# Order of the first expert's fetch behind the router, and of the high parts ahead of layer 1

### What does this kernel compute?

```python
def sandwich_layer(x, cond, P, l, latent):
    ...
    h = rmsnorm(x, gn[0]) * (1 + sc1) + sh1
    y, ctx_out = token_mixers(h, P, l, latent)
    x = x + gt1 * rmsnorm(y, gn[1])
    h = rmsnorm(x, gn[2]) * (1 + sc2) + sh2
    f = swiglu(...) if l % 2 == 0 else moe_swiglu(...)
    x = x + gt2 * rmsnorm(f, gn[3])

def moe_swiglu(h, w_router, wg, wu, wd):
    logits = (h @ w_router).astype(F32)
    top_v, top_i = lax.top_k(logits, TOP_K)
    wts = jax.nn.softmax(top_v, axis=-1)
    combine = jnp.sum(jax.nn.one_hot(top_i, N_EXPERTS, dtype=F32) * wts[..., None], axis=-2)
    out = jnp.zeros_like(h)
    for e in range(N_EXPERTS):
        out = out + combine[..., e:e + 1] * swiglu(h, wg[e], wu[e], wd[e])
    return out
```

### What does the change do?

On VectorE, the low parts of the first expert's first two units go ahead of the router's copies. The copy of `pos` goes right behind the mask, and then comes the first `fetch`; the weights, the clearing of `f_acc` (now in two halves) and the table of second blocks go behind it, through a new argument `between` of `experts`. ScalarE's exponential for the weights goes there too. At the start of layer 1, ScalarE makes one high part ahead of the squares and two behind them, instead of three ahead.

```diff
-        rt_v = steps("router_dve", ... "mk", "d", "x1", "rc", "w2", "a1", "a2", "cmb", "pos", "acc", ...
+        rt_v = steps("router_dve", ... "mk", "pos", "d", "x1", "rc", "w2", "a1", "a2", "cmb", ("acc", 2), ...
...
-        def experts(eng, fetch, body, back):
+        def experts(eng, fetch, body, back, between=lambda: None):
...
             for f in (3, 4, 5, 6):
                 fetch(0, 0, 0, f)
+            between()
             at_(0, 0, u_moe, 0, prev=False)
...
                 if l:
-                    for n in range(WRING):
+                    high(act, up)
+                ss_(l, 0, lambda g: xt[:, g, :], x_there)
+                if l:
+                    for n in range(1, WRING):
                         high(act, up + n)
-                ss_(l, 0, lambda g: xt[:, g, :], x_there)
-                if l == 0:
+                else:
                     first_high(0)
...
-                    act.wait_ge(rt_v.sem, rt_v.at("d"))
-                    ort.inc(AC(rcol[3], rcol[2], ACT.Exp), "ex")
+                    def second_weight():
+                        act.wait_ge(rt_v.sem, rt_v.at("d"))
+                        ort.inc(AC(rcol[3], rcol[2], ACT.Exp), "ex")
...
-                    experts(act, fetch, body, back)
+                    experts(act, fetch, body, back, second_weight)
...
+                    low(dve, u_moe)
+                    low(dve, u_moe + 1)
                     dve.wait_ge(rt_p.sem, rt_p.at("lp"))
                     r(CP(lgp, ps[:, 0, 0:G * P]), "lp")
...
                     r(TT(mk, f1, f2, ALU.add), "mk")
-                    r(TT(dd, m2, m1, ALU.subtract), "d")
-                    dve.wait_ge(rt_a.sem, rt_a.at("ex"))
-                    (x1, rc, w2, a1, a2, cmb)
                     dve.wait_ge(rt_p.sem, rt_p.at("pos"))
                     r(CP(pos, ps[:, 1, 0:24]), "pos")
-                    r(dve.memset(f_acc, 0.0), "acc")
-                    (ov, cum, ovi, eq0, id0, ... n, tab)
+
+                    def weights_and_counts():
+                        r(TT(dd, m2, m1, ALU.subtract), "d")
+                        dve.wait_ge(rt_a.sem, rt_a.at("ex"))
+                        (x1, rc, w2, a1, a2, cmb)
+                        for g in range(G):
+                            r(dve.memset(f_acc[:, g], 0.0), "acc")
+                        (ov, cum, ovi, eq0, id0, ... n, tab)
...
                                 for x in range(4):
-                                    low(dve, n + x, r)
+                                    if not (isinstance(i, int) and i == 0 and f == 0 and x < 2):
+                                        low(dve, n + x, r)
...
-                    experts(dve, fetch, body, back)
+                    experts(dve, fetch, body, back, weights_and_counts)
```

More of the change, by code:

```diff
@@ L386, in program @@
         rt_v = steps("router_dve", 1, ["lp", "lg", "m1", "e1", ("c1", 2), "f1", "l2", "m2", "e2", ("c2", 2), "f2",
-                                       "mk", "d", "x1", "rc", "w2", "a1", "a2", "cmb", "pos", "acc",
+                                       "mk", "pos", "d", "x1", "rc", "w2", "a1", "a2", "cmb", ("acc", 2),
                                        "ov", "cum", "ovi"] + [x % j for j in range(EXTRA) for x in ("eq%d", "id%d")]
@@ L2184, in _ @@
                     r(TT(mk, f1, f2, ALU.add), "mk")
-                    r(TT(dd, m2, m1, ALU.subtract), "d")
-                    dve.wait_ge(rt_a.sem, rt_a.at("ex"))
[L2187 to L2192, removed]
+                    seen = cut(tokf, 8280, (1,))
@@ L2193, in _ @@
                     dve.wait_ge(rt_p.sem, rt_p.at("pos"))
                     r(CP(pos, ps[:, 1, 0:24]), "pos")
-                    r(dve.memset(f_acc, 0.0), "acc")
[L2198 to L2208, removed]
+                    def weights_and_counts():
+                        r(TT(dd, m2, m1, ALU.subtract), "d")
+                        dve.wait_ge(rt_a.sem, rt_a.at("ex"))
+                        r(TS(x1_, ex, 1.0, None, ALU.add), "x1")
+                        r(dve.reciprocal(rc, x1_), "rc")
+                        r(TT(w2, ex, rc, ALU.mult), "w2")
+                        r(TT(a1, f1, wide(rc), ALU.mult), "a1")
+                        r(TT(a2, f2, wide(w2), ALU.mult), "a2")
+                        r(TT(cmb, a1, a2, ALU.add), "cmb")
+                        for g in range(G):
+                            r(dve.memset(f_acc[:, g], 0.0), "acc")
+                        ov, cum, ovi, eq = (cut(tokf, 8244 + 8 * j, (NEXP,)) for j in range(4))
+                        idf = cut(tokf, 8276, (EXTRA + 1,))
+                        r(TS(ov, pos[:, 16:24], P + 0.5, None, ALU.is_gt), "ov")
+                        r(dve.tensor_tensor_scan(cum, con[:, K_ONE:K_ONE + NEXP], ov, 0.0, ALU.mult, ALU.add), "cum")
+                        r(TT(ovi, ov, con[:, K_IOTA:K_IOTA + NEXP], ALU.mult), "ovi")
+                        for j in range(EXTRA):
+                            r(STT(eq, cum, float(j + 1), ovi, ALU.is_equal, ALU.mult), "eq%d" % j)
+                            r(dve.tensor_reduce(idf[:, j:j + 1], eq, AX_X, ALU.add), "id%d" % j)
+                        r(CP(idf[:, EXTRA:EXTRA + 1], cum[:, NEXP - 1:NEXP]), "n")
+                        r(CP(over_tab[:, :], idf), "tab")
```

### What does the profiler show before the change?

The page is one execution under the profiler, slowest core; times in us unless marked ns, Lnnn a source line. Parts: engine busy times, 40 slices in busy tenths (PEclk is TensorE's granted clock), DMA queues, the critical chain, the costliest instruction groups (busy, mean ns, idle before and its releaser), DMA issues.

```text
span 2207.5 us, 30213 instructions
## 1 busy us (share of the span) xinstructions
PE 2079.7 (94%) x11648; PEld 1753.5 (79%) x11648; DVE 1573.0 (71%) x1581; ACT 1202.8 (54%) x1299; POOL 173.3 (8%) x207
## 2 busy tenths in 40 slices
PE   5999899989997999899996999999999999999996
PEld 2988677768996998687775888888888888888884
DVE  3778355755444777455746888898898888898885
ACT  2544333634334544333634777777777767777773
POOL 2021232000000021223000000000000000000000
PEclk9999999999998999999997999999999999999998
DMA  8645355445553554343352999999999999999993
GB/s 286 195 155 173 130 182 187 154 132 163 186 192 99 158 185 154 126 144 125 126 190 85 378 346 372 354 363 352 352 364 348 357 356 365 351 362 357 360 361 122
DMA packets 254537, 537.79 MB, mean 244 GB/s; under 512 B 9540, under 2 KB 56708, under 8 KB 252356
## 3 DMA queue, kind: packets, MB, share of 16 engines
q1 hardware_dynamic: 250884, 527.16, 68.0%
q0 software_dynamic: 3520, 8.75, 1.2%
HBM read 532.21 MB, written 3.67 MB: 243 GB/s over the span
## 4 chain that ended last, share of the span: by engine, by line
issue 51%; PE 1%; DVE 0%; ACT 0%; POOL 0%; DVEq 0%; POOLq 0%; ACTq 0%
PE ps L1335 0%; PE ps L1343 0%; PE ps L1345 0%; PE ps L1143 0%; ACT dnx L901 0%; POOL small L650 0%; PE ps L1362 0%; ACT dnx L890 0%; DVE xt L1716 0%; DVEq L132 0%; PE ps L1354 0%; DVE dnx L1920 0%; PE ps L1366 0%; PE ps L1391 0%; DVE dnx L1934 0%
## 5 line engine op out<-in xcount | busy, mean ns | idle before, releaser
L451 DVE TENSOR_TENSOR wsp<-ring,wsp 128x2048 fp32r<-128x2048 f32 x341 | 776.9, 2289 | 138.8 <-ACT wsp L446 137.2
L446 ACT ACTIVATE wsp<-ring 128x2048 fp32r<-128x2048 f32 x341 | 650.6, 1915 | 216.0 <-PE ps L1128 215.4
L1125 PE MATMUL ps<-wsp,hT 128*128 128x512 f32 (+1 forms) x3328 | 740.7, 371 | 11.2 <-DVE hT L1691 4.7
L1125 PEld LDWEIGHTS ps<-wsp,hT 128*128 128x128 f32 x3328 | 576.0, 189 | 116.1 <-issue 6.2
L1128 PE MATMUL ps<-wsp,hT 128*128 128x512 f32 (+1 forms) x1664 | 388.7, 367 | 0.1
L1128 PEld LDWEIGHTS ps<-wsp,hT 128*128 128x128 f32 x1664 | 290.1, 189 | 52.4 <-DVE wsp L451 0.5
L1125 PE MATMUL ps<-wsp,fT 128*128 128x512 f32 x1072 | 265.6, 392 | 2.6 <-ACT wsp L446 2.6
L451 DVE TENSOR_TENSOR wsp<-qreg,wsp 128x2048 fp32r<-128x2048 f32 x112 | 252.1, 2287 | 12.6 <-ACT wsp L446 11.9
L1125 PEld LDWEIGHTS ps<-wsp,fT 128*128 128x128 f32 x1072 | 201.9, 189 | 45.2 <-issue 3.4
L446 ACT ACTIVATE wsp<-qreg 128x2048 fp32r<-128x2048 f32 x112 | 212.8, 1916 | 10.8 <-PE ps L1128 10.8
L1920 DVE TENSOR_TENSOR dnx<-ps,dnx 128x512 f32<-128x512 f32 x96 | 66.2, 690 | 109.6 <-PE ps L1345 109.1
(11 more groups left out here) (281 smaller groups left out, 1907.9 us busy)
## 6 DMA issues: line engine op xcount, KB each, us to landing
ring<-in_w_e_up SPq DMA_DIRECT2D x112, 1024.0 KB, 7.4
qreg<-in_w_e_gate SPq DMA_DIRECT2D x110, 1024.0 KB, 6.8
ring<-in_w_e_down SPq DMA_DIRECT2D x110, 1024.0 KB, 7.1
ring<-in_w_in SPq DMA_DIRECT2D x60, 1024.0 KB, 5.3
ring<-in_w_ada SPq DMA_DIRECT2D x48, 1024.0 KB, 5.3
ring<-in_w_ff_gate SPq DMA_DIRECT2D x11, 1024.0 KB, 5.4
ring<-in_w_ff_up SPq DMA_DIRECT2D x11, 1024.0 KB, 5.4
ring<-in_w_ff_down SPq DMA_DIRECT2D x11, 1024.0 KB, 5.5
```

The costliest lines, as they stand in the source:

```text
L446: act.activation(part(u, 0), unit(u), ACT.Copy).then_inc(unit_hi, 1)
L451: dve.tensor_tensor(part(u, 1), unit(u), part(u, 0).bitcast(F32), ALU.subtract).then_inc(unit_lo, 1)
L1125: mm(o, (hi, lo)[x], part(u, 0)[:, c:c + wide], start=(first and x == 0), stop=False)
```

### How fast was the old version?

| | |
|---|---|
| three executions | 2206.27, 2206.95, 2210.33 us |
| profiled execution, its own time | 2209.33 us |
| its span in the trace | 2207.5 us |
| mean granted clock of TensorE | 0.979 |
| TensorE busy | 2079.7 us (94%) |
| VectorE busy | 1573.0 us (71%) |
| ScalarE busy | 1202.8 us (54%) |
| moved by DMA | 537.79 MB, mean 244 GB/s |

### Did it help?

The edit hardly moved the run time (-0.19%).

With the change the kernel took 2203.64 us (median of 20 executions, 2199.02 to 2209.84), beside 2208.06 us for the kernel before (20 executions, 2203.86 to 2213.45). The ratio is 0.9981 with a 95% interval of 0.9973 to 0.9990, so the change saves about 4.2 us, by the interval 2.2 to 6.0. The profiled execution after took 2208.02 us (span 2206.1 us), 4.4 us above its median. Its span against the 2207.5 us of before is therefore no measure of the change; single stretches have to be compared.

What follows compares the result with a forecast made beforehand. At two joints, chains of small VectorE and ScalarE steps set the time with TensorE nearly idle; behind them TensorE sets the pace. Gains of 2.8 + 1.9 = 4.7 us gave 2202.2 us, range 2198.8 to 2205.3.

Steps and rivals of the forecast that it cites:

- Layer 1's start: Start of layer 1: with one high part first, squares follow x directly and the mean comes at about 711.15, saving 2.8 us.
- The two high parts behind the squares: Start of layer 1, ScalarE: they need 3.7 us, end at about 714.8 just as ScalarE is next wanted, and cost nothing.
- The router: Router and first fetch: first expert's input ready 2.4 us earlier; after TensorE's wait for the third low part, 1.9 us gained.
- the late third low part: First expert: weights and table delay the third low part, so TensorE waits about 0.5 to 0.9 us for it.
- the 2.5 us that was counted for them: Router's head: two low parts of 2.2 us each in a 2.06 us gap make the whole router slip 2.5 us.
- the 4.9 us of the forecast: Router: counts copied some 0.5 us earlier, selection starting right behind them, so selection about 4.9 us earlier before the opposing slip.
- The forecast's strongest way to the other side: Delayed router and late third low part eat the second gain; late high parts hold layer 1's norm: about 2208.5 us.
- Its second half: Layer 1's norm: the two late high parts hold its evacuations; part of the way to about 2208.5 us.
- The clock: TensorE's clock after the shorter pauses may add or take a microsecond or two, outside the summed terms.
- The sum: Whole kernel: 2.8 us at layer 1's start plus 1.9 us at the router, 4.7 us, giving 2202.2 us.
- Nothing is given back behind the two places: Behind both joints TensorE sets the pace, 3,328 products having 11.2 us idle ahead, so early gains should reach the end.

### Why was the prediction right in its sum and wrong in one of its terms?

**Main cause.** The order of squares and high parts ahead of layer 1 gives nearly all of the measured gain. With that order alone the kernel took 2204.81 us against 2209.68 us of the kernel before on the same chip, a ratio of 0.9981 (0.9971 to 0.9991), the same ratio as with the whole change; the 3.0 us that its stretch of the trace shows lie within that interval (2.0 to 6.4 us). With the router's part alone it took 2209.85 us, a ratio of 1.0003 (0.9993 to 1.0013), so that part gave 1.5 us at most.

**Layer 1's start, forecast 2.8 us: held.** From the update of x to the mean the trace shows 6.61 us before and 3.74 us after, 2.87 us less, and the stretch from there to layer 1's first products and beyond gives nothing back. The two high parts behind the squares cost nothing, as forecast: they end at 717.08 us, and ScalarE is next wanted at 717.21 us.

**The router, forecast 1.9 us: mis-sized, the trace shows 0.26 us.** This is the term that failed. The forecast said that the first expert's selection matrix, and its input with it, would be 2.4 us earlier, and that the late third low part would leave 1.9 us of this. Counted from the first square of layer 1's attention output, the selection was 1.89 us earlier, the expert's first products 1.00 us, its first SiLU 0.26 us. Three things took the rest.

- The two low parts that were put ahead of the router's first copy cost more than the 2.5 us that was counted for them. With them put back behind the weights and the table the selection came 4.97 us earlier than before, close to the 4.9 us of the forecast; with them ahead of the router's copy, 1.89 us. They cost 3.08 us: 2.27 us by which the copy slipped (its input was there at 1173.53 us, and it began at 1175.86 us, when VectorE was through with the low parts), and most of the rest because the gate's products, which TensorE does between logits and counts, ran at the low clock and held the counts 0.86 us behind the mask instead of 0.06 us. The granted clock fell from 1.00 while they ran; before, it fell when they were done. The fall itself did not move: it came 20.4 to 20.6 us behind the first square in both traces, although TensorE had stood 2.80 us ahead of the logits' last products, waiting for the late copy, where before it stood 0.55 us.
- The gather took 0.88 us longer from its start to the expert's first products (8.09 against 7.21 us). Its 32 products took 6.68 us against 5.79 us. The granted clock was 0.50 when the gather began, and rose to 1.00 between 1191 and 1192 us before and between 1190 and 1191 us after: some 4 us into the gather before, and some 6 us after. Behind the first square that is 34.0 to 34.2 us in both traces, and again with the router's part alone: the gather began 1.9 us earlier, the rise did not, and so more of its products ran at the low level. By these rows that is some 1.8 us more at half the clock, an estimate of 0.9 us lost, beside the 0.88 us measured. The rise is not tied to the first square in every kernel: with the two low parts moved into the wait for the gather, the gather began at 25.0 us and the rise came at 30.2 to 30.4 us.
- From the first products to the first SiLU it took 12.36 us against 11.62 us, 0.74 us more. The wait for the third low part, which the forecast put at 0.5 to 0.9 us and counted at 0.5, measured 0.85 us.

That the place of the two low parts is what cost the most was shown by moving them alone: in VectorE's wait for the gather the copy, the gate's products and the counts are as fast as before, the first SiLU comes 3.51 us earlier than after the change, and the kernel took 2199.51 us, a ratio of 0.9956 (0.9943 to 0.9969) to the kernel before. There they cost nothing: from the gather's start to the expert's first products it took 7.74 us with them, and 7.77 us with them put back behind the weights. Putting them behind the weights is worse: the expert's first products came 3.4 us earlier than after the change, yet the first SiLU came 4.94 us later, as TensorE stood 6.28 us for its first low part and then ran at half clock, and the kernel was where it had been (0.9999).

The forecast's strongest way to the other side came true in its first half: the delayed router and the late third low part, with the longer gather, left 0.26 us of the second gain. Its second half, that the late high parts hold the evacuations of layer 1's norm, did not.

**The clock, forecast as a microsecond or two either way.** Some 1.7 us of the loss (0.80 at the counts, 0.88 at the gather) is of this kind, so the size of the warning was right, but it stood beside the sum, not in the term where it acted. It also spoke of shorter pauses, while the pause ahead of the logits' last products grew from 0.55 to 2.80 us. The Trainium skill's page "TensorE: Matmul & The Clock Gate", section "What's actually happening", says that the clock is by default at its low level and that activity releases it. The rows agree: the granted clock is 1.00 or 0.50 in the stretches cut finely enough, that is 2.4 or 1.2 GHz, and in the kernel before the router's stretch from 1178.1 to 1185.7 us, with TensorE busy for 2.30 of 7.6 us, has 0.50, while the rise comes within the gather, in which TensorE works without a gap (3.38 of the 3.38 us from 1187.62 to 1191.00 us).

**The sum.** The forecast was 4.7 us and 2202.2 us; measured were about 4.2 us (2.2 to 6.0) and 2203.64 us. The traces' parts give 2.87 + 0.26 = 3.1 us, which lies within the interval. That the time was met although one of two terms was nearly absent is in part luck: that term was the smaller one, and executions of one kernel spread by some 10 us.

**Nothing is given back behind the two places: held, as far as the traces tell.** TensorE's idle time ahead of the experts' high products is 11.2 us in either trace, and the stretch from the first SiLU to the end took 1001.05 us before and 1000.77 us after; where its work is the same, that stretch varies by 1.6 us between traces.

### What carries over to other kernels?

Work that is moved into a wait has to fit it: here 4.48 us of low parts were put into a gap of 2.06 us at the head of an in-order chain, though a wait of 4.5 us, for the gather, stood further along the same chain, where the same work cost nothing. Where a chain crosses to TensorE and back, price its products at the clock that the profile grants there, and ask what else TensorE does between: a delay of 2.3 us became one of 3.1 us that way. Do not take it that the clock moves along with the work: here its fall and its rise stayed in place while the chain moved by some 2 us, and 0.9 us of a lead of 1.9 us was lost in one gather. And test the parts of a change alone: the sum looked right while one of its parts gave nothing.

### What was not expected of the hardware?

It was not expected how much varies where nothing was changed. In layer 0's start, ahead of all that was edited, 32 products with 32 columns of weights took 1.93 us in the trace of before and 3.64 us in the trace of after, with a granted clock of 1.00 in both stretches (49.0 to 53.0 us before, 49.8 to 53.9 us after). From the timelines of TensorE, before and then after:

```profile
49.50 1.93 PE L1152 MATMUL ps<-hT,wba 128*32 128x256 f32 x32
```

```profile
50.22 3.64 PE L1156 MATMUL ps<-hT,wba 128*32 128x256 f32 x32
```

```profile
49.80:53.90 4.10, 4.07 (x34) 1.64 (x34) 2.36 (x2) 0.00 (x0) 0.00 (x0) 1.00 0.13 20
```

The last row is the busy time by stretch of the kernel after. With layer 1's order alone the same products took 3.22 us, with the other three variants 1.93 us. What decides this is open. It does not stand alone: from the start to the first square of layer 0's last sum, all of it ahead of what was edited, the six traces took 700.28 to 706.07 us. That is why a change of a few microseconds is read here by stretches.
